# Latent attention: rotation without a second query projection, three heads' outputs split in other buffers, residual scaled ahead of the value chunks

**Trace summary.** One profiled execution on the slowest core, in us unless ns is written; L12 is line 12 of the kernel. 1 busy time (PEld: TensorE's weight loads), 2 busy tenths in 40 slices (PEclk: granted clock), 3 DMA queues, 4 the chain that ended last, 5 costly groups with the idle time before them and its releaser, 6 DMA issues.

```text
span 1975.3 us, 24342 instructions
## 1 busy us (share of the span) xinstructions
PE 1917.8 (97%) x9606; PEld 1602.5 (81%) x9606; DVE 1400.4 (71%) x2091; ACT 833.0 (42%) x1324; POOL 226.7 (11%) x233
## 2 busy tenths in 40 slices
PE   8999999999999999999999999999999989999997
PEld 6888887778788889888888888778888878788886
DVE  5477766998889678848755874556555568798884
ACT  5233334442233356644323443444434344455442
POOL 2133321002201330010000001100000101010011
PEclk9999999999999999999999999999999989999998
DMA  5212123335544431134443433321111323332421
GB/s 185 75 58 65 54 65 96 138 132 191 201 152 152 142 124 42 45 106 139 149 163 125 144 112 96 107 64 40 36 37 39 114 68 128 91 134 75 150 95 53
DMA packets 60531, 206.55 MB, mean 105 GB/s; under 512 B 6785, under 2 KB 7233, under 8 KB 59265
## 3 DMA queue, kind: packets, MB, share of 16 engines
q1 hardware_dynamic: 52864, 191.36, 29.1%
q10 hardware_dynamic: 7552, 13.64, 2.0%
HBM read 194.48 MB, written 10.49 MB: 104 GB/s over the span
## 4 chain that ended last, share of the span: by engine, by line
PE 70%; DVE 19%; ACT 6%; issue 3%; POOL 1%; DMA 0%; ACTq 0%; DVEq 0%; SPq 0%
PE PS L335 18%; PE PS L339 17%; PE PS L338 17%; DVE wlo L1899 4%; DVE col_f L2140 2%; PE PS L448 2%; PE PS L954 2%; ACT whi L1221 2%; PE PS L342 2%; PE PS L345 1%; PE PS L346 1%; PE PS L746 1%; PE PS L943 1%; DVE q L2062 1%; PE PS L727 1%
## 5 line engine op out<-in xcount | busy, mean ns | idle before, releaser
L335 PE MATMUL PS<-nhi,whi 128*128 128x512 f32 x1456 | 587.8, 404 | 16.3 <-DVE wlo L1899 4.7
L339 PE MATMUL PS<-nhi,wlo 128*128 128x512 f32 x1456 | 570.4, 392 | 0.0
L338 PE MATMUL PS<-nlo,whi 128*128 128x512 f32 x1456 | 569.3, 391 | 0.0
L1899 DVE TENSOR_TENSOR wlo<-raw,whi 128x1024 fp32r<-128x1024 f32 x288 | 362.6, 1269 | 154.2 <-ACT whi L1221 152.9
L1221 ACT ACTIVATE whi<-raw 128x1024 fp32r<-128x1024 f32 x288 | 299.7, 1052 | 167.8 <-PE PS L335 97.8
L335 PEld LDWEIGHTS PS<-nhi,whi 128*128 128x128 f32 x1456 | 275.0, 189 | 78.6 <-issue 9.7
L339 PEld LDWEIGHTS PS<-nhi,wlo 128*128 128x128 f32 x1456 | 274.4, 188 | 59.1
L338 PEld LDWEIGHTS PS<-nlo,whi 128*128 128x128 f32 x1456 | 275.4, 189 | 51.5 <-issue 1.0
L2800 POOL TENSOR_TENSOR diag<-diag,sqb 128x512 f32<-128x512 f32 (+1 forms) x56 | 72.9, 1301 | 758.6 <-ACT sqb L1230 675.8
L335 PE MATMUL PS<-hh_f,whi 128*128 128x512 f32 x352 | 137.2, 390 | 0.0
L339 PE MATMUL PS<-hh_f,wlo 128*128 128x512 f32 x352 | 137.0, 389 | 0.0
(11 more groups left out here) (371 smaller groups left out, 3285.7 us busy)
## 6 DMA issues: line engine op xcount, KB each, us to landing
raw<-in_stream SPq DMA_DIRECT2D x288, 512.0 KB, 3.5
aw_f<-in_ada SPq DMA_DIRECT2D x48, 512.0 KB, 4.5
rows<-sd_f ACTq DMA_DIRECT2D x32, 256.0 KB, 2.3
rows_h<-rows SPq DMA_DIRECT2D x8, 1024.0 KB, 6.3
wd_f<-in_decay ACTq DMA_DIRECT2D x16, 256.0 KB, 3.2
hT<-in_xT SPq DMA_DIRECT2D x8, 256.0 KB, 6.8
out<-hT SPq DMA_DIRECT2D x8, 256.0 KB, 2.0
wd_f<-in_filt_out ACTq DMA_DIRECT2D x8, 128.0 KB, 3.0
```

Of the source, the lines that this page charges most:

```text
L335: op = e.matmul(out, hi, xh, start=first, stop=False)
L338: e.matmul(out, hi, xl, start=False, stop=False)
L339: return e.matmul(out, lo, xh, start=False, stop=last)
L1899: e.tensor_tensor(m.wlo[:, c % HL, :], m.raw[:, c % RAW, :], m.whi[:, c % HL, :].bitcast(F), SUB).then_inc(*s.w_lo.tick(c))
```

**Starting point.**

- time, median of three runs: 1975.39 us (1974.87 to 1976.33)
- profiled execution, its own time: 1977.09 us
- span of that profile: 1975.3 us
- PE (TensorE matmul) busy: 1917.8 us, 97%, 9606 matmuls
- DVE (VectorE) busy: 1400.4 us, 71%
- ACT (ScalarE) busy: 833.0 us, 42%
- POOL (GpSimd) busy: 226.7 us, 11%
- chain that ended last: PE 70%, DVE 19%, ACT 6%, issue 3%, POOL 1%
- mean granted clock: 0.991

**Computes.**

```python
def apply_rope(x, cos, sin):      # halves of 32: (x1 cos - x2 sin, x2 cos + x1 sin)
    ...
def mla_mixer(a, ac, cos, sin, w_in, q_norm_g, kv_norm_g, w_uq, w_ukv, w_out, ctx_out):
    def project(t):
        cq, ckv, k_rope, gate = jnp.split(t @ w_in, splits, axis=-1)
        q = (rmsnorm(cq, q_norm_g) @ w_uq).reshape(B, n, MLA_HEADS, MLA_NOPE + MLA_ROPE)   # 8, 128 + 64
        kv = (rmsnorm(ckv, kv_norm_g) @ w_ukv).reshape(B, n, MLA_HEADS, MLA_NOPE + MLA_V)  # 8, 128 + 128
        return q[..., :MLA_NOPE], q[..., MLA_NOPE:], kv[..., :MLA_NOPE], k_rope, kv[..., MLA_NOPE:], gate
    qn, qr, kn, kr, v, gate = project(a)               # 512 positions
    qr = apply_rope(qr, cos[:, None, :], sin[:, None, :])
    kr = apply_rope(kr, cos, sin)
    qnc, qrc, knc, krc, vc, gatec = project(ac)        # 256 context positions
    # softmax over 512 + 256 keys of (qn kn + qr kr) * scale, times v
    y = (o * jax.nn.silu(gate)) @ w_out
```

**Change tried.**

- `uq` keeps each rotated query row once. `proj` of an even head projects three tiles for it instead of six; three places of the stream are left empty (`skip(3)`), so that the chunks stay aligned.
- ScalarE copies the projected rows from PSUM to `a.sg[:, 0, :]`. The product with the cosines is VectorE's. The product with the sines is made in four quarters of 32 partitions, read from one quarter and written to its neighbour's: on VectorE for head 0, on GpSimd for heads 2, 4 and 6. The signs of the sine table are turned round.
- ScalarE's high halves of the rotated query (`qr`) come later, at the first step of the gate projection. The gate's tanh of an even head after the first waits for GpSimd's quarters.
- Outputs of heads 0, 1 and 2 are split into free halves of `qr`, `qn` and `kn` instead of `nhi` and `nlo`, during `proj(7)`, not after it. Heads 3 to 6 are split in `begin`.
- The scaling of `hT` by `final_norm` moves ahead of the value chunks.
- `tkc` gets buffers of its own for even heads; the banks of `tr` and of the first three output columns change; the weave takes 15 side steps a head instead of 18 for odd heads.

```diff
@@ memory
+            nh, nl = [[x[:, k, :] for k in range(3, KD)] for x in (m.nhi, m.nlo)]
+            a.oh = [a.qr[:, 0, 0, :], a.qn[:, 0, 0, :], a.kn[:, 0, 0, 0:T]] + nh
+            a.ol = [a.qr[:, 0, 1, :], a.qn[:, 0, 1, :], a.kn[:, 0, 1, 0:T]] + nl
-            a.tk, a.tkc = m.acc, m.sqb[:, 1, 0:TC]
+            a.tk = m.acc
+            spare = [a.s[:, 1, 0:TC], *[a.v[:, 4:6, 128 * h:128 * h + 128] for h in (0, 2, 4)]]
+            a.tkc = [m.sqb[:, 1, 0:TC] if h % 2 else spare[h // 2] for h in range(KD)]
...
-MLA_BANKS = [{"tr0": 7, "tr1": 4, "qn": 5, "kn": 7, "knc": 4, "sg": 5}, {"qn": 7, "kn": 4, "knc": 5, "sg": 7}]
-MLA_OUT_BANKS = [7, 4, 5, 3, 0, 1, 2, 6]
+MLA_BANKS = [{"tr": 4, "qn": 5, "kn": 7, "knc": 4, "sg": 5}, {"qn": 7, "kn": 4, "knc": 5, "sg": 7}]
+MLA_OUT_BANKS = [4, 5, 7, 3, 0, 1, 2, 6]
@@ class Tiles
+    def skip(self, n):
+        assert len(self.spec) % 8 and len(self.spec) % 8 + n < 8
+        self.spec += [None] * n
@@ TensorE
             if h % 2 == 0:
-                for j in range(2):
-                    yield from project(bank["tr0" if j == 0 else "tr1"], "uq", 8 + 2 * (h // 2) + j, ("tr", h, j), a.cqh,
-                                       a.cql, lambda j=j: free_tr(j), ready_q, ks=3)
+                yield from project(bank["tr"], "uq", 8 + h // 2, ("tr", h), a.cqh, a.cql, free_tr, ready_q, ks=3)
+                tiles.skip(3)
...
-            return project(MLA_OUT_BANKS[i], "mla_out", i, ("mla_out", i), nhi, nlo, free, operands_ready("mo"))
+            return project(MLA_OUT_BANKS[i], "mla_out", i, ("mla_out", i), a.oh, a.ol, free, operands_ready("mo"))
...
-                weave(attend(h), proj(h + 1), 16, 12 if h % 2 == 0 else 18)
+                weave(attend(h), proj(h + 1), 16, 12 if h % 2 == 0 else 15)
@@ ScalarE
             if z == 0:
                 yield from w.steps(3)
-                yield from w.steps(3)
-            yield from w.steps(1)
-            if z == 0:
-                q.wait_ge(*s.made_v.at("qs", h))
-                for x in range(2):
-                    ps = slice(64 * x, 64 * x + 64)
-                    e.activation(a.qr[ps, y, x, :], a.tr[ps, 0, :], ACT.Copy).then_inc(*s.made_a.tick("qr", h, x))
-            yield from w.steps(2)
+                q.wait_ge(*s.filled.at("tr", h))
+                q.wait_ge(*(s.taken_v.at("mo", h - 2) if h else s.nlo.at("n4", KD - 1)))
+                e.activation(a.sg[:, 0, :], B[MLA_BANKS[0]["tr"]], ACT.Copy).then_inc(*s.taken_a.tick("tr", h))
+                run(w.steps(3))
+            yield from w.steps(3)
...
-            yield from w.steps(KD - 3 if z else KD - 1)
+            for n, _ in enumerate(w.steps(KD - 3 if z else KD - 1)):
+                if z == 0 and n == 0:
+                    q.wait_ge(*s.made_v.at("qs", h))
+                    for x in range(2):
+                        ps = slice(64 * x, 64 * x + 64)
+                        e.activation(a.qr[ps, y, x, :], a.tr[ps, 0, :], ACT.Copy).then_inc(*s.made_a.tick("qr", h, x))
+                if h == KD - 1 and n in (0, 2, 4):
+                    hi_of(n // 2)
+                yield
             q.wait_ge(*s.filled.at("sg", h))
+            if z == 0 and h:
+                q.wait_ge(*s.made_p.at("turn", h, 3))
...
         def hi_of(j):
             q.wait_ge(*s.taken_v.at("mo", j))
-            q.wait_ge(*s.filled.at("sg", KD - 1))
-            e.activation(in_blocks(m.nhi[:, j, :]), a.o[j], ACT.Copy).then_inc(*s.nhi.tick("mo", j))
+            if j < 3:
+                q.wait_ge(*s.sc_mm.at("m", 6 if j else 5, 3))
+            else:
+                q.wait_ge(*s.filled.at("sg", KD - 1))
+            e.activation(in_blocks(a.oh[j]), a.o[j], ACT.Copy).then_inc(*s.nhi.tick("mo", j))
 
         def begin():
-            hi_of(1)
             for i in range(3):
                 for k in range(KD - 1):
                     w.tiles(1)
-                    if i == 0 and k + 2 < KD - 1:
-                        hi_of(k + 2)
+                    if i == 0 and k + 3 < KD - 1:
+                        hi_of(k + 3)
                     yield
@@ VectorE
+        q.wait_ge(*s.rb.at("n4h"))
+        for k in range(KD):
+            h = m.hT[:, k, :]
+            e.scalar_tensor_tensor(h, h, pc("final_norm", k), m.rb[:, :], MUL, MUL).then_inc(*s.h.tick("final", k))
         for g in range(2):
             for k in range(2):
                 w.tiles(4)
...
-        q.wait_ge(*s.rb.at("n4h"))
-        for k in range(KD):
-            h = m.hT[:, k, :]
-            e.scalar_tensor_tensor(h, h, pc("final_norm", k), m.rb[:, :], MUL, MUL).then_inc(*s.h.tick("final", k))
...
             if z == 0:
-                for j in range(2):
-                    yield from w.steps(3)
-                    q.wait_ge(*s.filled.at("tr", h, j))
-                    q.wait_ge(*s.made_v.at("cs", j))
-                    if h == 0:
-                        q.wait_ge(*s.acc.at("mq", 2))
-                    e.tensor_tensor(tr[:, j, :], B[bank["tr0" if j == 0 else "tr1"]], a.cs[:, j, :],
-                                    MUL).then_inc(*s.taken_v.tick("tr", h, j))
-                q.wait_ge(*s.taken_v.at("tr", h, 1))
-                e.tensor_tensor(tr[:, 0, :], tr[:, 0, :], tr[:, 1, :], ADD).then_inc(*s.made_v.tick("qs", h))
+                yield from w.steps(3)
+                run(w.steps(3))
+                if h == 0:
+                    q.wait_ge(*s.taken_a.at("tr", 0))
+                    q.wait_ge(*s.made_v.at("cs", 1))
+                    q.wait_ge(*s.acc.at("mq", 2))
+                    for r in range(4):
+                        part, to = slice(32 * r, 32 * r + 32), slice(32 * (r ^ 1), 32 * (r ^ 1) + 32)
+                        e.tensor_tensor(tr[to, 1, :], a.sg[part, 0, :], a.cs[part, 1, :],
+                                        MUL).then_inc(*s.made_v.tick("turn", r))
...
             if not z:
                 yield
+                q.wait_ge(*s.taken_a.at("tr", h))
+                q.wait_ge(*s.made_v.at("cs", 0))
+                e.tensor_tensor(tr[:, 0, :], a.sg[:, 0, :], a.cs[:, 0, :], MUL).then_inc(*s.made_v.tick("tr", h))
+                q.wait_ge(*(s.made_p.at("turn", h, 3) if h else s.made_v.at("turn", 3)))
+                q.wait_ge(*s.made_v.at("tr", h))
+                e.tensor_tensor(tr[:, 0, :], tr[:, 0, :], tr[:, 1, :], ADD).then_inc(*s.made_v.tick("qs", h))
...
-            yield from w.steps(KD - 5 if z else KD - 3)
+            for n, _ in enumerate(w.steps(KD - 5 if z else KD - 3)):
+                if h == KD - 1:
+                    lo_of(n)
+                yield
@@ GpSimd
+    for h in range(2, KD, 2):
+        q.wait_ge(*s.taken_a.at("tr", h))
+        q.wait_ge(*s.made_v.at("cs", 1))
+        q.wait_ge(*s.made_v.at("kn", h - 1, 1))
+        for r in range(4):
+            src, to = slice(32 * r, 32 * r + 32), slice(32 * (r ^ 1), 32 * (r ^ 1) + 32)
+            e.tensor_tensor(a.tr[to, 1, :], a.sg[src, 0, :], a.cs[src, 1, :], MUL).then_inc(*s.made_p.tick("turn", h, r))
```

More of the change, by code:

```diff
@@ L268, in in_blocks, with like @@
     return x.rearrange("p (b c) -> p b c", b=4)
+def like(x, y):
+    return y if len(x.shape) == 2 else y.rearrange("p (b c) -> p b c", b=x.shape[1])
 class Views:
@@ L876, in proj, with free_tr @@
             bank = MLA_BANKS[h % 2]
[L878 to L882, removed]
+            def free_tr():
+                q.wait_ge(*(s.taken_v.at("kn", h - 1, 0) if h else s.taken_a.at("mv", 1, 4)))
             def free_qn():
@@ L896, in proj @@
                 w = tiles.take([("ukv", k, h)])
-                if k == 0:
-                    q.wait_ge(*(s.taken_v.at("kn", h - 1, 1) if h % 2 else s.taken_v.at("tr", h, 0)))
+                if k == 0 and h % 2:
+                    q.wait_ge(*s.taken_v.at("kn", h - 1, 1))
+                elif k == 0:
+                    q.wait_ge(*(s.taken_v.at("sg", h - 1) if h else s.rb.at("mk", 4)))
                 op = mm_w(B[bank["kn"]], w, a.ckh[:, k, 0:T], a.ckl[:, k, 0:T], k == 0, k == 1)
@@ L901, in proj @@
                     op.then_inc(*s.filled.tick("kn", h, 0))
-                if k == 0:
-                    q.wait_ge(*(s.taken_v.at("sg", h - 1) if h % 2 else s.taken_v.at("tr", h, 1)))
+                if k == 0 and h % 2:
+                    q.wait_ge(*s.taken_v.at("sg", h - 1))
+                elif k == 0:
+                    q.wait_ge(*s.taken_a.at("tr", h))
                 op = mm_w(B[bank["knc"]][:, 0:TC], (w[0], w[1], None), a.ckh[:, k, T:], a.ckl[:, k, T:], k == 0, k == 1)
@@ L961, in free @@
                 if i < 3:
-                    q.wait_ge(*s.taken_v.at(*(("sg", KD - 1), ("kn", KD - 1, 0), ("kn", KD - 1, 1))[i]))
+                    q.wait_ge(*s.taken_v.at(*(("kn", KD - 1, 0), ("kn", KD - 1, 1), ("sg", KD - 1))[i]))
                 elif i < 7:
@@ L1653, in proj @@
             e.activation(a.kn[:, z, 0, 0:T], a.tk, ACT.Copy).then_inc(*s.made_a.tick("kn", h, 0))
-            e.activation(a.kn[:, z, 0, T:], a.tkc, ACT.Copy).then_inc(*s.made_a.tick("kn", h, 1))
```

(57 more changed lines are left out.)

**Estimate beforehand.** TensorE was taken to bound the kernel where the change acts. Gains of 8.3 + 4 + 0.5 = 12.8 us were to bring 1975.4 to about 1962.6 us; predicted 1963 us, 8 times in 10 between 1957 and 1970.

**Outcome.** New time over old: 0.9961, so close to no change.

| | before | changed |
|---|---|---|
| time, median of five runs each, on one chip | 1975.53 us (1974.87 to 1977.18) | 1968.29 us (1966.59 to 1968.52) |
| span of the profile | 1975.3 us | 1966.7 us |
| PE matmuls | 9606 | 9570 |
| PE busy | 1917.8 us | 1905.0 us |
| GpSimd busy | 226.7 us | 246.7 us |

The ratio is 0.9961, 95% interval 0.9950 to 0.9972: faster by 7.2 us. The PE count fell by exactly the 36 matmuls, and its busy time by 12.8 us. The busy time is not what was gained: TensorE is also idle for longer now.

The account below looks back on a forecast made before the run.

Parts of the forecast that it names:

- 4 us at the last head's start: Head of the last attention block: outputs split earlier in other buffers; of 5.9 us pause and low clock, 4 us counted.
- 0.5 us for the earlier scaling: Ahead of the first head: scaling the residual earlier moves eight 0.7 us VectorE operations out of the burst, gaining 0.5 us.
- 36 x 0.23 = 8.3 us, all on the chain: Attention loop: dropping the second rotated query projection saves 36 matmuls of 0.23 us on the chain that sets the end.
- off TensorE: Three pairs of heads: quarter products run on GpSimd, some 5.4 us a pair, used about half a head later.
- have slack: Attention loop: ScalarE and VectorE split as much as before, but have slack; VectorE's at the row maximum is 1.2 us each.
- The strongest way to the other side: VectorE waits for GpSimd's products, TensorE pauses, clock falls: some 6 us lost at three pairs, about 1981 us; slower 0.06.

**Why the prediction was right in its time and wrong in its largest term.**

The forecast was 1963 us, between 1957 and 1970, by a sum of 8.3 us for 36 dropped matmuls, 4 us at the last head's start and 0.5 us for the earlier scaling. The kernel took 1968.3 us, inside the range and 7.2 us faster than before (ratio 0.9961, 0.9950 to 0.9972). It is the width of the range, and not the sum, that covered it: the largest term came to a quarter of its size, and the smallest to four times its size. What was gained came mostly from elsewhere than forecast.

The pieces below are read from one trace of each kernel. The attention stage is the time from the last matmul that spreads the key norm to the first that spreads the next norm; a pair of heads is the time from the first transposes of head 1 to those of head 3.

**The main cause of the gain is that the outputs of heads 0 to 2 are split a projection earlier.** With this alone added, the kernel before had its attention stage shortened by 5.2 of the 8.5 us that the whole change takes from it (282.4 to 277.2 us; whole kernel 0.9977, 0.9967 to 0.9986, and 3.4 us between the medians). Two pauses of 1.4 us at the last head's start and some 8 us at a granted clock of 0.50 and 0.73 were gone; the clock read 1.00 there. The step was right: 4 us forecast, 5.2 measured alone and 4.4 beside the dropped projection. Those 0.8 us are no property of the split; the same two pauses were followed by 8 us at 0.67 and 0.90 in the trace of the kernel with the dropped projection alone. A pause of 0.7 us for the last head's softmax stays.

**The step that failed is "36 x 0.23 = 8.3 us, all on the chain".** The matmuls went, and the pitch is 0.23 us. But with the dropped projection alone the stage was 2.1 us shorter than before (whole kernel 0.9991, 0.9981 to 1.0001, an interval that includes no change), and 0.9 of these lie behind the loop over heads, where nothing was dropped. The dropped matmuls had stood in time in which TensorE would otherwise have waited, and what replaced them costs VectorE time. Of 6.2 us due in the loop 2.7 came, and ahead of it 1.4 us were lost where 2.1 were due. The missing time is in three places:

- *The first block of each odd head.* The transposes there wait for ScalarE's copy and exponent, then on VectorE for the low half of a weight chunk, the gate, the gated output, and last the scaling: 5.8 us before and after. TensorE comes there one tile sooner and now waits 0.74 us, where it had waited 0.21 us. With the scaling moved ahead of VectorE's other three, a pair of heads went from 52.4 to 51.5 us; this was measured in a kernel that leaves out GpSimd's products, and not in the changed kernel itself. With 18 side steps in place of 15, which put a second tile into that block, the block stayed as long, 6.73 us with two and 6.72 with one, the tile was missed later, and a pair took 53.6 us in place of 53.1.
- *GpSimd's quarter products.* The forecast had them "off TensorE" with their result in time. Their result was in time; the damage was another. While they run, VectorE's scaling of the softmax takes 1.47 us in place of 0.62 and the low half before it 1.47 in place of 1.23, and TensorE waits 0.4 to 0.5 us. Without the products a pair went from 53.1 to 52.4 us.
- *Head 0.* The part up to the first transposes took 1.4 us more with the dropped projection alone (30.8 against 29.4 us), where its 9 matmuls should have saved 2.1. Two pauses of TensorE account for most of it, and they have different causes. TensorE waits 1.4 us for the low half of a weight chunk; it is ready when it was before, and the dropped matmuls had filled the time up to it. Then it waits 1.6 us in place of 0.6 for the projected query, which VectorE makes behind the four quarter products: they are 2.83 us in a row, and VectorE's way through the rotation took 4.0 us in place of 3.1. This split is read from the traces; no run isolates it.

**The statement that ScalarE and VectorE "have slack" rested on an average.** VectorE's 39.9 us of idle time before 32 row maxima gave 1.2 us each; but in the first block of each odd head scaling and row maximum follow the gated output with no gap at all, and there a TensorE that comes sooner only waits.

**The residual's scaling was worth 2.0 us, not 0.5.** Put back alone it lengthened the stage from 273.9 to 275.9 us and the pauses of TensorE for VectorE ahead of the first head from 1.3 to 3.0 us. The failed part is again the filler: in the kernel before, the same burst had cost TensorE one wait of 0.6 us, since nine matmuls, dropped by the change, covered the scalings. The 2.0 us are what the move is worth beside the dropped projection; in the kernel before alone it was not measured.

**The strongest way to the other side was right in kind and some ten times too large.** It had VectorE late because of GpSimd, TensorE waiting and the clock falling, 6 us a pair. VectorE was late by contention, not by waiting for the result; a pair of heads lost 0.7 us by it, and the granted clock stayed at 1.00 in the loop.

The Trainium skill has the contention as a rule: "SBUF — State Buffer", section "Who interferes with whom", says that GpSimd and VectorE share a pair of ports which is locked for a whole instruction, that a `tensor_scalar` in a fast mode and a `tensor_tensor` with two inputs in SBUF can need it, and that the later one waits. The trace agrees for both, each time for the operation that began later: the low half took 1.47 us in place of 1.23, begun during a GpSimd product of 1.29 us; the next product, begun during that low half, 2.16 us in place of 1.29; and the scaling, begun during that product, 1.47 us in place of 0.62. By that rule the quarter products could have been priced ahead, as an estimate: up to one product's 1.3 us on each operation of VectorE that meets one.

**What to carry to other kernels.**

Work dropped from an engine that is nearly always busy is worth its time only where no other engine's work is due just behind it. Look at each place in the repeated pattern: where a chain on other engines ends just in time for the next step, the work between was filler, and its removal turns into a wait unless the chain is shortened too (here, with the operation that TensorE needs first in VectorE's order, 0.95 us a pair of heads, measured without GpSimd's products). Work handed to GpSimd is not free for VectorE either, and four products of 32 partitions cost four times one of 128.

**What the runs showed of the hardware.**

- A GpSimd product on SBUF and VectorE's operations held each other up by as much as 0.87 us: 0.62 to 1.47 us for a 128x768 scaling, 1.29 to 2.16 us for a 32x512 product on GpSimd. A row maximum read from PSUM, begun at 1367.78 us beside the third product, took its usual 0.94 us.
- A product of 32x512 takes about 0.7 us on VectorE (2.83 us for four) and 1.28 us and more on GpSimd, about as much as one of 128x512 there (1.35 us).
- Single pauses of TensorE of 0.4 to 1.3 us left the granted clock at 1.00. Two of 1.4 us with three matmuls between them were followed by a stretch at 0.50 (the lower level) in the kernel before, and with the dropped projection alone by 4 us at 0.67. In the latter trace two of 1.4 and 1.6 us, 4.7 us apart and with 15 matmuls between them, left it at 1.00, ahead of the first head.
- A pause cost 0.95 us a pair of heads where the trace lists 0.74 us of idle time: the listed time starts at the end of a matmul of 0.39 us, and the usual pitch is 0.23 us.
